# Down projections with the folded weight pairs placed two by two, and the ring's low parts made ahead of the inner weight sums

## The chip, the cores and the metric

One Trainium2 chip, one core of it. The metric is the device time of one execution in microseconds, as the median of several runs.

## What is computed

Two layers of a transformer on 256 tokens of width 2048, in float32: attention (a sliding window with sinks in the first layer, three gated branches in the second), then a gated feed-forward part with a short convolution. The change touches only the last product of the feed-forward part, which is done once in each layer:

```python
def conv_ffn(h, w_gate, w_up, conv_w, conv_b, w_down):
    a = causal_dwconv(h @ w_gate, conv_w, conv_b)
    return (jax.nn.silu(a) * (h @ w_up)) @ w_down      # w_down: 5632 x 2048
```

## The kernel before

All weights come as one stream of chunks of 128 x 1024 float32 values (`CW`, two tiles of 128 x 512). A ring of `RING = 4` slots holds them. SyncE loads a chunk into `raw`, ScalarE copies it rounded into `whi` (the high part, in a format of fewer bits), VectorE puts the rest `raw - whi` into `wlo` (the low part), and TensorE adds up three products for one full product: high with high, high with low, low with high. A slot is loaded again when its low part has been made.

The down projection multiplies `hid` (256 tokens x 5632, as high and low parts) by `w_down`. The output has four column blocks of 512; two at a time are made by one run of `down_pair`, so there are two runs in each layer and four in the kernel. A run goes over 2 x 22 chunks (`CHF = 22` for each of its two column blocks, `k` 0 and 1) in the order that `down_order` writes out. `DOWN_ORDERS` holds the order of the first run of a layer, with a lead of 4 and 2 plain chunks, and that of the second, with 3 and 1.

A plain chunk takes 12 matmuls (`plain_down`, L980). Nine chunks of each column block (`FOLDED`) are not plain: chunk c of block 0 and chunk c of block 1 stand next to each other as a folded pair. The 2 x 2 tiles of weights and the 2 x 2 tiles of activations of such a pair are multiplied by Winograd's form of Strassen's scheme, with 7 products in place of 8, so with 21 matmuls (`folded_down`, lines L992 to L994 for the three parts of a product). Three of the seven products read the ring directly; they come first. Four read sums of weight tiles, `fold_w`, with high part `fold_w_hi` and low part `fold_w_lo`, four tiles each. There is one buffer for each. Activation sums come from memory into `sums_in`, two buffers, by GpSimd's queue (L858).

What VectorE does for a pair is `fold_split`: a first sum of two tiles at once (L2116), a third and a fourth sum that follow from it (L2120, L2122), the low parts of the ring for the pair (L2124 for half of slot b, L2125 for all of slot a, which releases `lo_ready`), then the low parts of the sums, tiles 0 and 1 (L2127) and tiles 2 and 3 (L2129), which release `fold_w_low`. ScalarE's `fold_split` makes the high parts (L1617, L1618 for the ring, L1620, L1622 for the sums). Behind each pair both engines split two plain chunks (L2087 on VectorE, L1575 on ScalarE).

The waits around it: ahead of the first sum VectorE waits for `fold_used >= 4*(q-1)+2`, that is until TensorE has done the first two of the four products with sums of the pair before (15 of its 21 matmuls), and for both slots of `raw`. Ahead of the third sum it waits for all four. TensorE waits for `lo_ready` ahead of a pair, for `fold_w_low` ahead of its 10th matmul, and again ahead of its 16th. SyncE (`fetch_down`) loads a slot of a pair again when its low parts and all four sums are made. Each engine takes its instructions in the order written.

## Time and profile before

| | us |
|---|---|
| median of 3 runs | 2091.71 |
| lowest, highest | 2091.66, 2092.8 |
| the profiled execution | 2091.4 |
| its span in the trace | 2089.6 |

The profile is of one execution. Its span runs from the first to the last instruction recorded; the execution's own time is 1.8 us more. The engines are TensorE (PE, and PEld for its weight loads), VectorE (DVE), ScalarE (ACT), GpSimd (POOL) and SyncE (SP). The down projections are the stretches from about 749 to 974 us (first layer) and from about 1845 to 2071 us (second layer).

### The profile page before, as it was taken

How to read it: one execution, taken by the hardware profiler on the slowest of the kernel's cores; microseconds unless marked ns; L12 is line 12 of the kernel's file. 1: busy time of each engine (PE TensorE's matmuls, PEld its weight loads, DVE VectorE, ACT ScalarE, POOL GpSimd, SP SyncE). 2: the span in 40 equal slices, each digit the busy share in tenths (PEclk: the TensorE clock that was granted, in tenths of full speed). 3: DMA queues.
4: the chain of work that ended last, by engine and by line, in shares of the span. 5: the costliest groups of instructions: out<-in, count | busy, mean ns of one | idle time of the engine just before them, and what ended most of it. 6: DMA issues, size and time to landing. Idle time of an engine off the chain costs nothing.

```text
span 2089.6 us, 34571 instructions
## 1 busy us (share of the span) xinstructions
PE 2081.1 (100%) x12077; PEld 1785.7 (85%) x12077; DVE 1531.7 (73%) x2364; ACT 1131.4 (54%) x1723; POOL 316.2 (15%) x518
## 2 busy tenths in 40 slices
PE   9999999999999999999999999999999999999999
PEld 9997788888888888888999987888888888888887
DVE  7655687776777788888876655586776776788887
ACT  6675564444444455555656776464444444455554
POOL 4452000000000000000065773000000000000000
PEclk9999999999999999999999999999999999999999
DMA  7444456656556677775673333456656656677674
GB/s 255 147 159 165 153 190 211 201 196 204 192 187 213 202 242 251 231 252 178 235 254 122 102 112 123 157 188 210 204 195 201 194 187 211 204 241 254 232 252 154
DMA packets 119075, 410.80 MB, mean 197 GB/s; under 512 B 15090, under 2 KB 19650, under 8 KB 118466
## 3 DMA queue, kind: packets, MB, share of 16 engines
q1 hardware_dynamic: 108466, 373.63, 53.8%
q0 software_dynamic: 8064, 29.36, 4.5%
q10 hardware_dynamic: 2448, 6.53, 0.9%
q8 instruction: 59, 0.97, 0.2%
q14 instruction: 38, 0.31, 0.1%
HBM read 396.84 MB, written 12.62 MB: 196 GB/s over the span
## 4 chain that ended last, share of the span: by engine, by line
PE 97%; DVE 2%; issue 0%; ACT 0%; DMA 0%; POOL 0%; POOLq 0%; ACTq 0%; DVEq 0%
PE set L874 32%; PE set L878 16%; PE set L980 13%; PE set L1252 10%; PE set L952 8%; PE set L992 3%; PE set L994 3%; PE set L993 3%; PE set L1326 1%; PE set L1094 1%; PE set L1300 1%; PE set L1348 1%; PE set L1126 1%; PE set L1302 0%; PE set L1350 0%; DVE wlo L2087 0%
## 5 line engine op out<-in xcount | busy, mean ns | idle before, releaser
L2087 DVE TENSOR_TENSOR wlo<-raw,whi 128x1024 fp32r<-128x1024 f32 x631 | 775.2, 1236 | 303.0 <-ACT whi L1575 301.5
L874 PE MATMUL set<-hs,whi 128*128 128x512 f32 x2896 | 952.9, 395 | 0.2
L1575 ACT ACTIVATE whi<-raw 128x1024 fp32r<-128x1024 f32 x631 | 660.9, 1056 | 528.8 <-PE set L878 339.2
L878 PE MATMUL set<-hs,wlo 128*128 128x256 f32 x2896 | 682.7, 281 | 0.0
L878 PEld LDWEIGHTS set<-hs,wlo 128*128 128x128 f32 x2896 | 535.0, 188 | 60.0 <-DVE wlo L2087 0.8
L874 PEld LDWEIGHTS set<-hs,whi 128*128 128x128 f32 x2896 | 498.2, 189 | 69.3 <-issue 1.1
L980 PE MATMUL set<-whi,hid 128*128 128x512 f32 x784 | 223.1, 395 | 0.1
L1252 PE MATMUL set<-hs,whi 128*128 128x256 f32 x1280 | 213.3, 287 | 0.1
L1252 PEld LDWEIGHTS set<-hs,whi 128*128 128x128 f32 x1280 | 176.6, 189 | 2.8 <-issue 1.0
L980 PEld LDWEIGHTS set<-whi,hid 128*128 128x128 f32 x784 | 147.1, 188 | 36.5 <-issue 0.9
L952 PE MATMUL set<-whi,os 128*128 128x512 f32 x464 | 133.9, 398 | 0.0
L1252 PE MATMUL set<-hs,wlo 128*128 128x256 f32 x640 | 132.2, 281 | 0.0
L980 PE MATMUL set<-wlo,hid 128*128 128x512 f32 x392 | 125.3, 396 | 0.0
L2190 DVE TENSOR_TENSOR gate_in<-half,set 128x256 f32<-128x256 f32 x176 | 62.3, 417 | 67.3 <-ACT half L1587 67.3
L952 PEld LDWEIGHTS set<-whi,os 128*128 128x128 f32 x464 | 85.6, 188 | 17.8
L1252 PEld LDWEIGHTS set<-hs,wlo 128*128 128x128 f32 x640 | 100.3, 189 | 0.0
L851 POOL DMA_DIRECT2D sums_kept<-sums_both x20 | 11.0, 550 | 577.6 <-DVE sums_both L2755 577.6
L1829 ACT ACTIVATE probs<-scored,neg_max 128x128 f32<-128x128 f32 x192 | 85.2, 448 | 12.1 <-DVE neg_max L2498 12.1
L1587 ACT ACTIVATE half<-set 128x1024 f32<-128x1024 f32 x46 | 47.1, 1025 | 77.7 <-PE set L874 77.7
L848 POOL COPY cw<-conv_sb 128x16 f32 x20 | 40.7, 2034 | 319.7 <-DVE gate L2789 319.7
L980 PEld LDWEIGHTS set<-wlo,hid 128*128 128x128 f32 x392 | 73.6, 188 | 17.4
L797 POOL TENSOR_SCALAR probs<-probs,recip,gates 128x128 f32<-128x128 f32 (+1 forms) x128 | 79.5, 634 | 45.9 <-DVE recip L2532 44.0
(275 smaller groups left out, 2457.8 us busy)
## 6 DMA issues: line engine op xcount, KB each, us to landing
raw<-in_stream SPq DMA_DIRECT2D x703, 512.0 KB, 3.9
sums_in<-sums_kept POOLq DMA_DIRECT2D x36, 512.0 KB, 4.4
sums_kept<-sums_both POOLq DMA_DIRECT2D x20, 512.0 KB, 5.0
gain_rows<-rows ACTq DMA_DIRECT2D x4, 1024.0 KB, 6.9
xT<-in_x SPq DMA_DIRECT2D x8, 256.0 KB, 8.0
out_y<-out_f SPq DMA_DIRECT2D x8, 256.0 KB, 2.4
bo_rows<-rows ACTq DMA_DIRECT2D x1, 768.0 KB, 8.6
wg_raw<-in_w_gates ACTq DMA_DIRECT2D x1, 768.0 KB, 4.4
```

The lines of the kernel that those rows point to most:

```text
L797: ins = nc.gpsimd.tensor_scalar(e, e, r, gates[:, t, c:c + 1], ALU.mult, ALU.mult)
L874: return mm(sets[set_of(u)][:, t, 0:2 * w], whi[:, slot, cols], r, start=first, stop=final)
L878: return mm(sets[set_of(u)][:, t, w:2 * w], wlo[:, slot, cols], r[:, 0:w], start=False, stop=False)
L952: ins = mm(sets[0][:, CK * (k % 2) + t, :], source[:, kt, part], w[:, g % RING, cols], start=kt == 0 and i == 0, stop=final)
L980: ins = mm(sets[0][:, CK * k + t, :], hid[:, CK * c + j, part], w[:, g % RING, cols], start=starts, stop=final)
L992: mm(bank, h_hi, w_hi, start=start, stop=False)
L993: mm(bank, h_hi, w_lo, start=False, stop=False)
L994: return mm(bank, h_lo, w_hi, start=False, stop=stop)
L1252: ins = mm(sets[0][:, banks[t // 2], (t % 2) * S:(t % 2 + 1) * S], w, r[:, S:2 * S] if i == 1 else r[:, 0:S], start=kt == 0 and i == 0 and ...
L1575: A(whi[:, slot, :], raw[:, slot, :], ACT.Copy).then_inc(hi_ready, 1)
L1829: ins = A(probs[:, pair_block % 2, b, h, cols], scored[:, b, h, cols], ACT.Exp, bias=neg_max[:, b, h, t:t + 1], scale=-1.0, accum_out=sums ...
L2087: V.tensor_tensor(wlo[:, slot, :], raw[:, slot, :], whi[:, slot, :].bitcast(F32), ALU.subtract).then_inc(lo_ready, 1)
```

## The change

`down_order` takes the number of plain chunks behind each folded pair from a new table `GAPS` instead of putting two (one of each column block) behind each: none behind the first pair, four behind the second, and so on; the ninth pair follows four plain chunks. In `fold_split` VectorE makes the ring's low parts directly behind the first sum, ahead of the third and fourth sums. The splits of the plain chunks leave `fold_split` and stand in the loop of `down_pair`, on ScalarE and VectorE, so that they follow the new order. A second form of the first sum, for a pair whose slots don't lie side by side, is added; the built program has none of it, since all pairs begin at an even slot.

```diff
--- before.py
+++ after.py
@@ -90,6 +90,7 @@
 BLOCK_SPLITS = (8, 10, 12, 14)
 FIRST_PRODUCTS = 10
 FOLDS = 9
+GAPS = (0, 4, 0, 4, 0, 4, 0, 4)
 FOLDED = tuple(CK * q + 1 for q in range(FOLDS))
 MADE = NF - 1
 PLAIN = [c for c in range(CHF) if c not in FOLDED]
@@ -97,12 +98,15 @@
 
 def down_order(lead):
 
-    order = [(k, c) for k in range(CK) for c in PLAIN[:lead[k]]]
+    left = [PLAIN[:] for _ in range(CK)]
+    order = [(k, left[k].pop(0)) for k in range(CK) for _ in range(lead[k])]
+    k = 0
     for q, c in enumerate(FOLDED):
         order += [(0, c), (1, c)]
-        if q < FOLDS - 1:
-            order += [(k, PLAIN[lead[k] + q]) for k in range(CK)]
-    return order + [(k, c) for k in range(CK) for c in PLAIN[lead[k] + FOLDS - 1:]]
+        for _ in range(GAPS[q] if q < FOLDS - 1 else 0):
+            order.append((k, left[k].pop(0)))
+            k = 1 - k
+    return order + [(k, c) for k in range(CK) for c in left[k]]
 
 
 DOWN_ORDERS = down_order((4, 2)), down_order((3, 1))
@@ -1620,8 +1624,6 @@
                 A(fold_w_hi[:, 0:2], fold_w[:, 0:2], ACT.Copy).then_inc(fold_w_high, 1)
                 act.wait_ge(fold_w_made, 3 * q + 3)
                 A(fold_w_hi[:, 2:4], fold_w[:, 2:4], ACT.Copy).then_inc(fold_w_high, 1)
-                split(g + CK)
-                split(g + CK + 1)
 
             def share_split(u):
 
@@ -1636,7 +1638,9 @@
                     split(g0 + i)
                 for f in range(FOLDS):
                     fold_split(u, f)
-                for i in range(fold_at(u, FOLDS - 1) + RING, done + RING):
+                    for i in range(fold_at(u, f) + CK, fold_at(u, f + 1) if f < FOLDS - 1 else 0):
+                        split(g0 + i)
+                for i in range(fold_at(u, FOLDS - 1) + CK, done + RING):
                     if norm_next and i == done + RING - 1:
                         share_split(u)
                     split(g0 + i)
@@ -2108,27 +2112,30 @@
                 g = first_chunk(u) + fold_at(u, n)
                 a, b = g % RING, (g + 1) % RING
                 w11, w21 = raw[:, a, 0:UNIT], raw[:, a, UNIT:CW]
-                quarters = raw[:, a:a + CK, :].rearrange("p s (j f) -> p (s j) f", j=CK)
+                w12, w22 = raw[:, b, 0:UNIT], raw[:, b, UNIT:CW]
                 if q > 0:
                     dve.wait_ge(fold_used, 4 * (q - 1) + 2)
                 dve.wait_ge(raw_in[a], 16 * (g // RING + 1))
                 dve.wait_ge(raw_in[b], 16 * ((g + 1) // RING + 1))
-                V.tensor_tensor(fold_w[:, 0:2], quarters[:, 2:4], quarters[:, 0:3:2], ALU.subtract).then_inc(fold_w_made, 1)
+                if a + 1 < RING:
+                    quarters = raw[:, a:a + CK, :].rearrange("p s (j f) -> p (s j) f", j=CK)
+                    V.tensor_tensor(fold_w[:, 0:2], quarters[:, 2:4], quarters[:, 0:3:2], ALU.subtract).then_inc(fold_w_made, 1)
+                else:
+                    V.tensor_tensor(fold_w[:, 0], w12, w11, ALU.subtract)
+                    V.tensor_tensor(fold_w[:, 1], w22, w12, ALU.subtract).then_inc(fold_w_made, 1)
+                dve.wait_ge(hi_ready, g + CK)
+                V.tensor_tensor(wlo[:, b, UNIT:CW], raw[:, b, UNIT:CW], whi[:, b, UNIT:CW].bitcast(F32), ALU.subtract)
+                V.tensor_tensor(wlo[:, a, :], raw[:, a, :], whi[:, a, :].bitcast(F32), ALU.subtract).then_inc(lo_ready, CK)
                 if q > 0:
                     dve.wait_ge(fold_used, 4 * q)
                 dve.wait_ge(fold_w_made, 3 * q + 1)
                 V.tensor_tensor(fold_w[:, 2], fold_w[:, 1], w11, ALU.add).then_inc(fold_w_made, 1)
                 dve.wait_ge(fold_w_made, 3 * q + 2)
                 V.tensor_tensor(fold_w[:, 3], w21, fold_w[:, 2], ALU.subtract).then_inc(fold_w_made, 1)
-                dve.wait_ge(hi_ready, g + CK)
-                V.tensor_tensor(wlo[:, b, UNIT:CW], raw[:, b, UNIT:CW], whi[:, b, UNIT:CW].bitcast(F32), ALU.subtract)
-                V.tensor_tensor(wlo[:, a, :], raw[:, a, :], whi[:, a, :].bitcast(F32), ALU.subtract).then_inc(lo_ready, CK)
                 dve.wait_ge(fold_w_high, 2 * q + 1)
                 V.tensor_tensor(fold_w_lo[:, 0:2], fold_w[:, 0:2], fold_w_hi[:, 0:2].bitcast(F32), ALU.subtract).then_inc(fold_w_low, 1)
                 dve.wait_ge(fold_w_high, 2 * q + 2)
                 V.tensor_tensor(fold_w_lo[:, 2:4], fold_w[:, 2:4], fold_w_hi[:, 2:4].bitcast(F32), ALU.subtract).then_inc(fold_w_low, 1)
-                split(g + CK)
-                split(g + CK + 1)
 
             def sum_shares(u):
 
@@ -2166,7 +2173,9 @@
                     split(g0 + i)
                 for f in range(FOLDS):
                     fold_split(u, f)
-                for i in range(fold_at(u, FOLDS - 1) + RING, done + RING):
+                    for i in range(fold_at(u, f) + CK, fold_at(u, f + 1) if f < FOLDS - 1 else 0):
+                        split(g0 + i)
+                for i in range(fold_at(u, FOLDS - 1) + CK, done + RING):
                     if i == fold_at(u, FOLDS - 1) + CK + RING:
                         sum_shares(u)
                     if norm_next and i == done + RING - 1:
```

VectorE at the start of the first down projection, before the change: the first folded pair, its two plain chunks, and what begins the second pair.

```order
L2116 TENSOR_TENSOR fold_w<-raw 128x1024
L2120 TENSOR_TENSOR fold_w<-fold_w,raw 128x512
L2122 TENSOR_TENSOR fold_w<-raw,fold_w 128x512
L2124 TENSOR_TENSOR wlo<-raw,whi 128x512
L2125 TENSOR_TENSOR wlo<-raw,whi 128x1024
L2127 TENSOR_TENSOR fold_w_lo<-fold_w,fold_w_hi 128x1024
L2129 TENSOR_TENSOR fold_w_lo<-fold_w,fold_w_hi 128x1024
L2087 TENSOR_TENSOR wlo<-raw,whi 128x1024 x2
L2116 TENSOR_TENSOR fold_w<-raw 128x1024
L2120 TENSOR_TENSOR fold_w<-fold_w,raw 128x512
```

And now, from the same place on (line numbers have moved: L2122 was L2116, L2127 and L2128 were L2124 and L2125, L2132 and L2134 were L2120 and L2122, L2136 and L2138 were L2127 and L2129):

```order
L2122 TENSOR_TENSOR fold_w<-raw 128x1024
L2127 TENSOR_TENSOR wlo<-raw,whi 128x512
L2128 TENSOR_TENSOR wlo<-raw,whi 128x1024
L2132 TENSOR_TENSOR fold_w<-fold_w,raw 128x512
L2134 TENSOR_TENSOR fold_w<-raw,fold_w 128x512
L2136 TENSOR_TENSOR fold_w_lo<-fold_w,fold_w_hi 128x1024
L2138 TENSOR_TENSOR fold_w_lo<-fold_w,fold_w_hi 128x1024
L2122 TENSOR_TENSOR fold_w<-raw 128x1024
L2127 TENSOR_TENSOR wlo<-raw,whi 128x512
L2128 TENSOR_TENSOR wlo<-raw,whi 128x1024
```

The two low parts of the ring have moved ahead of the third and fourth sums, and the second pair's first sum stands directly behind the first pair's last low part, with its own low parts behind it. The plain chunks of the ring come later; this is VectorE at the end of the second pair:

```order
L2136 TENSOR_TENSOR fold_w_lo<-fold_w,fold_w_hi 128x1024
L2138 TENSOR_TENSOR fold_w_lo<-fold_w,fold_w_hi 128x1024
L2091 TENSOR_TENSOR wlo<-raw,whi 128x1024 x4
L2122 TENSOR_TENSOR fold_w<-raw 128x1024
L2127 TENSOR_TENSOR wlo<-raw,whi 128x512
```

Four plain chunks follow it where there were two, and then the third pair.

TensorE at the end of the first pair, before the change (`set0` and `set1` are the two halves of the accumulators; L980 is a plain chunk, L992 to L994 a folded pair):

```order
L992 MATMUL set0<-fold_w_hi,hid 128x512
L993 MATMUL set0<-fold_w_lo,hid 128x512
L994 MATMUL set0<-fold_w_hi,hid 128x512
L980 MATMUL set0<-whi,hid 128x512 x2
L980 MATMUL set0<-wlo,hid 128x512 x2
L980 MATMUL set0<-whi,hid 128x512 x4
L980 MATMUL set0<-wlo,hid 128x512 x2
L980 MATMUL set0<-whi,hid 128x512 x4
L980 MATMUL set0<-wlo,hid 128x512 x2
L980 MATMUL set0<-whi,hid 128x512 x4
L980 MATMUL set0<-wlo,hid 128x512 x2
L980 MATMUL set0<-whi,hid 128x512 x2
L992 MATMUL set1<-whi,hid 128x512
```

And now, from the same place on (L984 was L980, L996 to L998 were L992 to L994):

```order
L996 MATMUL set0<-fold_w_hi,hid 128x512
L997 MATMUL set0<-fold_w_lo,hid 128x512
L998 MATMUL set0<-fold_w_hi,hid 128x512
L996 MATMUL set1<-whi,hid 128x512
L997 MATMUL set1<-wlo,hid 128x512
L998 MATMUL set1<-whi,hid 128x512
L996 MATMUL set0<-whi,hid 128x512
L997 MATMUL set0<-wlo,hid 128x512
L998 MATMUL set0<-whi,hid 128x512
L996 MATMUL set0<-whi,sums_in 128x512
L997 MATMUL set0<-wlo,sums_in 128x512
L998 MATMUL set0<-whi,sums_in 128x512
```

The 24 matmuls of the two plain chunks no longer stand between the first pair's last product with sums and the second pair's products from the ring.

## Rows read from the trace of the kernel before

**Rows 1.** The page: span, busy, chain, a weight load, issues of the sums.
```profile
span 2089.6 us, 34571 instructions
...
PE 2081.1 (100%) x12077; PEld 1785.7 (85%) x12077; DVE 1531.7 (73%) x2364; ACT 1131.4 (54%) x1723; POOL 316.2 (15%) x518
...
PE 97%; DVE 2%; issue 0%; ACT 0%; DMA 0%; POOL 0%; POOLq 0%; ACTq 0%; DVEq 0%
...
L980 PEld LDWEIGHTS set<-whi,hid 128*128 128x128 f32 x784 | 147.1, 188 | 36.5 <-issue 0.9
...
sums_in<-sums_kept POOLq DMA_DIRECT2D x36, 512.0 KB, 4.4
```

**Rows 2.** By stretches: both down projections, and five us near the end.
```profile
core 0: us, PE busy (x) PEld busy (x) DVE busy (x) ACT busy (x) POOL busy (x), PEclk, DMA share, GB/s
748.00:970.00 222.00, 221.94 (x955) 178.82 (x954) 190.39 (x198) 121.70 (x132) 9.68 (x18) 1.00 0.75 245
1850.00:2070.00 220.00, 219.94 (x945) 177.19 (x944) 190.43 (x197) 122.36 (x133) 8.60 (x16) 1.00 0.71 238
2080.00:2085.00 5.00, 4.32 (x35) 3.85 (x33) 4.03 (x11) 3.64 (x8) 0.00 (x0) 1.00 0.68 207
```

**Rows 3.** Waits: TensorE over the whole span, then weight loads within 748 to 970.
```profile
engine line waited for: us in total, times, longest us
PE set L1168 <- DVE hs L2227: 1.7, 4, 0.5
PE set L1212 <- POOL eps L662: 1.2, 1, 1.2
PE set L1063 <- DVE x_sb L2368: 0.8, 1, 0.8
PE set L1168 <- DVE y L2336: 0.2, 1, 0.2
PE set L1133 <- DVE x_sb L2360: 0.2, 1, 0.2
...
PEld set L980 <- issue: 0.5, 1, 0.5
```

**Rows 4.** In order of time, TensorE's matmuls, one folded pair and two plain chunks.
```profile
start us, us, engine line op out<-in xcount [idle before <-releaser]
...
797.39 0.39 PE L992 MATMUL set<-whi,hid 128*128 128x512 f32 x1
...
800.64 0.39 PE L994 MATMUL set<-fold_w_hi,sums_in 128*128 128x512 f32 x1
800.87 0.40 PE L992 MATMUL set<-fold_w_hi,sums_in 128*128 128x512 f32 x1
...
802.03 0.39 PE L994 MATMUL set<-fold_w_hi,hid 128*128 128x512 f32 x1
802.26 0.63 PE L980 MATMUL set<-whi,hid 128*128 128x512 f32 x2
...
807.86 0.39 PE L992 MATMUL set<-whi,hid 128*128 128x512 f32 x1
```

**Rows 5.** In order of time, VectorE, the next pair and its two plain chunks.
```profile
801.07 1.23 DVE L2116 TENSOR_TENSOR fold_w<-raw 128x1024 f32<-128x1024 f32 x1 [1.10 <-PE set L994]
802.46 0.69 DVE L2120 TENSOR_TENSOR fold_w<-fold_w,raw 128x512 f32<-128x512 f32 x1 [0.16 <-PE set L994]
803.19 0.69 DVE L2122 TENSOR_TENSOR fold_w<-raw,fold_w 128x512 f32<-128x512 f32 x1
803.79 0.69 DVE L2124 TENSOR_TENSOR wlo<-raw,whi 128x512 fp32r<-128x512 f32 x1
804.40 1.22 DVE L2125 TENSOR_TENSOR wlo<-raw,whi 128x1024 fp32r<-128x1024 f32 x1
805.53 1.22 DVE L2127 TENSOR_TENSOR fold_w_lo<-fold_w,fold_w_hi 128x1024 fp32r<-128x1024 f32 x1
806.67 1.22 DVE L2129 TENSOR_TENSOR fold_w_lo<-fold_w,fold_w_hi 128x1024 fp32r<-128x1024 f32 x1
807.80 1.22 DVE L2087 TENSOR_TENSOR wlo<-raw,whi 128x1024 fp32r<-128x1024 f32 x1
```

**Rows 6.** VectorE's waits in the first down projection.
```profile
DVE fold_w L2116 <- PE set L994: 13.3, 13, 1.8
```

**Rows 7.** In order of time, all engines, TensorE's stall and the first folded pair.
```profile
758.92 2.36 DVE L2087 TENSOR_TENSOR wlo<-raw,whi 128x1024 fp32r<-128x1024 f32 x2 [1.01 <-ACT whi L1575]
...
759.60 1.39 PE L980 MATMUL set<-whi,hid 128*128 128x512 f32 x4
...
760.26 0.30 PEld L980 LDWEIGHTS set<-whi,hid 128*128 128x128 f32 x2 [0.46 <-issue]
...
760.83 0.63 PE L980 MATMUL set<-wlo,hid 128*128 128x512 f32 x2
...
761.19 1.22 DVE L2116 TENSOR_TENSOR fold_w<-raw 128x1024 f32<-128x1024 f32 x1
...
765.96 0.40 PE L992 MATMUL set<-whi,hid 128*128 128x512 f32 x1
```

**Rows 8.** In order of time, ScalarE, the same folded pair as rows 5.
```profile
803.91 1.06 ACT L1622 ACTIVATE fold_w_hi<-fold_w 128x1024 fp32r<-128x1024 f32 x1 [0.52 <-DVE fold_w L2122]
...
810.42 0.63 ACT L1617 ACTIVATE whi<-raw 128x512 fp32r<-128x512 f32 x1 [1.24 <-DMA raw<-in_stream]
810.96 1.05 ACT L1618 ACTIVATE whi<-raw 128x1024 fp32r<-128x1024 f32 x1
```

**Rows 9.** One line each: VectorE's duration in ns, least, median, most.
```profile
L2116 DVE TENSOR_TENSOR fold_w<-raw x36: 1218/1226/1227, 761.2 to 2050.2; 128x1024 f32<-128x1024 f32 x36
...
L2124 DVE TENSOR_TENSOR wlo<-raw,whi x36: 682/684/693, 763.8 to 2053.0; 128x512 fp32r<-128x512 f32 x36
...
L2125 DVE TENSOR_TENSOR wlo<-raw,whi x36: 1217/1219/1222, 764.4 to 2053.6; 128x1024 fp32r<-128x1024 f32 x36
```

## The prediction

> **What bounds the kernel now.** The page first: TensorE is busy for 100% of the span and holds 97% of the chain that ended last [rows 1]. So nothing that is taken off another engine can shorten this kernel, unless TensorE waits for it somewhere. The view by stretches says the same of the two places that the change touches: in both down projections TensorE is busy to within 0.06 us of 222 and of 220 us, at a granted clock of 1.00, which is the 2.4 GHz level [rows 2]. The list of TensorE's waits has 4.1 us in the whole kernel, none of them in a down projection (its lines are L980 and L992 to L994); of weight loads it shows one idle place of 0.5 us in the first down projection, and as L980 has 0.9 us of it in the whole kernel, one like it in the second [rows 1, 3]. A better order can therefore win at most about 0.3 us at each of these two places (worked out below), under 0.03%. What is left to ask is whether the new order makes TensorE wait.
>
> For that the reader needs one folded pair in the order of time. TensorE issues the 21 matmuls of a pair in 4.87 us (797.39 to 802.26, 0.232 us each) and the 24 of the two plain chunks in 5.60 us (to 807.86, 0.233 each) [rows 4]. VectorE's row at 801.07 is the first sum of the next pair's weights. The engine stood idle for 1.10 us ahead of it, released by TensorE, and the row starts 0.43 us after the start of the 15th matmul (800.64), the last that reads the first half of `fold_w_hi` and `fold_w_lo` [rows 4, 5]. That is the wait `fold_used >= 4*(q-1)+2`: the sums have one buffer, so a pair's weight sums can't begin before TensorE has used the first two of the pair before. This wait is hard, and it ended last at 13 of the 18 pairs of the first down projection [rows 6]. It costs nothing now because 6 matmuls of the old pair and two plain chunks, 30 x 0.233 = 7.0 us of TensorE, still lie ahead of the new pair; VectorE has the ring's low parts ready 4.55 us after 801.07 (end of the row at 804.40) [rows 5].
>
> **The change, part by part.** No instruction is added or dropped. Three things move.
>
> *The order of chunks.* Of the 32 plain chunks that stood two by two, four now stand behind every second pair and none between the others. `GAPS` has eight gaps, four of them empty, and the order is run four times (two runs for each of two layers): 16 places in the program at which a pair follows a pair. There the cover shrinks from 30 matmuls to 6, or 1.4 us.
>
> *VectorE's order inside a pair.* The two low parts of the ring (were L2124, L2125) now follow the first sum directly. I take t = 0 at the start of the 15th matmul of the first pair of two and go through what VectorE does for the second. From one start to the next it takes 1.14 us behind an operation of 1,024 columns (805.53 to 806.67), 0.61 behind an independent one of 512 (803.79 to 804.40), and 0.73 where the next reads its result (802.46 to 803.19) [rows 5]. First sum: 0.43. Low part of b: 1.57. Low part of a: 2.18, its end 1.22 later, 3.40. That end releases `lo_ready`. How fast TensorE comes back is shown by its one stall: a low part that ends at 760.14 (758.92 + 1.22, the first of two), and four matmuls that take 1.23 us to the next row's start where 0.93 is normal. The delayed one was due at 760.07, it is 0.30 late, so it runs as if started 0.23 behind VectorE's end [rows 7]. Here: 3.63. Unhindered it would start at 7 x 0.233 = 1.63. **First stall: 2.00 us.**
>
> *The inner sums, now behind the low parts.* VectorE: third sum at 3.32 (TensorE's 21st matmul, at 1.40, is over by 1.83, so that wait is covered), fourth at 4.05 with its end at 4.74, low half 0 and 1 at 4.66, its end at 5.88. TensorE has nine matmuls from the ring, so it wants this half at 3.63 + 9 x 0.233 = 5.72 and gets it at 5.88 + 0.23 = 6.11. **Second stall: 0.39 us.** ScalarE's copy of halves 2 and 3 runs from 4.77 for 1.06 us, as at 803.91 [rows 8]; VectorE's last low half runs 5.87 to 7.09, and TensorE wants it six matmuls behind 6.11, at 7.51: covered, with 0.2 us to spare. In VectorE's old order the low part of a would end at 5.00 here (third sum 1.83, fourth 2.56, low parts 3.17 and 3.78), 1.6 us later. So this edit helps, but it can't take the first sum's wait away. At all other pairs it has the 2.0 us and more that the low parts now lie ahead of their use (804.40 + 1.22 against a weight load for 807.86) [rows 4, 5].
>
> *What is queued behind.* Behind VectorE's waiting instruction stand the ring's low parts, for which TensorE waits, and SyncE's refill of the slots, which now waits for the end of the fourth sum (4.74). At 805.62 such a release let two refills go, and ScalarE began on both at 810.42: 4.8 us [rows 5, 8]. Here they land at about 9.5; splitting both takes until about 12; TensorE wants the first behind the pair and two plain chunks, at 8.9 + 5.6 = 14.5. Covered by 2.5 us. The first plain chunk behind the two pairs uses slots refilled long before: its low part starts at 7.01, ends at 8.24, and is wanted about 8.7: covered by 0.4 us. GpSimd's load of the sums waits for the use two pairs back, and lands in 4.4 us [rows 1]; the four plain chunks (11.2 us) lie between: covered.
>
> *Does VectorE catch up?* A round is now two pairs and four plain chunks. VectorE's starts add up to about 6.6 us for a pair and 1.14 for a chunk: 17.8 us [rows 5]. TensorE's round is 2 x (4.87 + 5.60) = 20.9 us, with the stalls 23.3. VectorE has 5.5 us spare, so the first of the next two pairs is ready: ScalarE may fill its slots when two plain chunks are used, at about 14.7, VectorE's low parts end at about 18.1, TensorE wants them at 19.9. The first pairs of two, and the ninth, cost nothing, and each round starts afresh. The start of a down projection, where VectorE comes late (its first sum at 761.19, the pair wanted at 765.96) [rows 7], has the same sequence and the same cover.
>
> **The sum.** 16 x (2.00 + 0.39) = 38.2 us. The two stalls of 0.3 us that were there lie ahead of the first pair and stay. The profiled execution took 2091.4 us (span 2089.6), which becomes 2129.6; the median of the runs stands 0.3 above it: **2129.9 us**, 1.8% slower. The bounds of each term: both stalls together are 5.88 + r - 1.63 - 9 x 0.233, or 2.15 + r, where r is TensorE's return. At once (r = 0) gives 2.15 us a place and 2126 us; a whole weight load of 0.19 more (188 ns, [rows 1]; r = 0.42) gives 2.57 and 2133. I take 0.23, the one such return that the trace measures.
>
> **Rivals.**
> - *The backlog grows.* The cover of 0.2 us (last low half) and of 0.4 us (first plain chunk behind) fails, or two refills at once come late, so that a third wait appears in each round. For it: VectorE is busy for 190 of 222 us and DMA for 0.75 of the time already [rows 2]. Against: 5.5 us spare in a round. At 1 us more for each of 16 rounds: 2146 us. Chance 12%.
> - *Part of the wait is hidden.* The ring's low parts would be made before the first sum's wait ends, and only the inner sums are late. Third sum then at 1.83, fourth 2.56, low half 3.17 to 4.39, TensorE at 4.62 against 3.72: 0.9 us, 16 times, 2106 us. Against it: the order of VectorE shows the first sum ahead of both low parts, and the engine takes its instructions in turn. Chance 8%, with all else between 2100 and 2120.
> - *The clock falls.* The longest waits of TensorE now are 0.8 and 1.2 us [rows 3], and the stretch that holds the first of them stays at 1.00 [rows 2]; none of 2.0 us is shown. If a stall let the clock go to the 1.2 GHz level for the 21 matmuls of the pair that follows, each would take about 0.21 us more (512 columns at either level), 4.5 us for a pair, 72 us in all: 2202 us. Chance 5%.
> - *Not slower.* This needs stalls of under 0.26 us (4.2 us in all, 0.2%). VectorE's chain from the release to the low parts' end would have to take 1.2 us instead of 3.0, and the inner sums to shrink alike; its operations of 1,226, 684 and 1,219 ns vary by under 2% over 36 instances [rows 9]; or if the two pairs didn't stand side by side on TensorE, which the order shows they do. Chance 3%; of this faster 1%, as there is under 1 us to win.
>
> The Trainium skill bears on the third (TensorE: Matmul & The Clock Gate, section "Part 1: The HAM clock gate"): the gate passes half the pulses after the array has been idle for long enough, and all of them when it has been busy again. By that rule the idle places here would decide; the trace has no case as long, so it neither agrees nor disagrees.
>
> **How the numbers follow.** The forecast (stalls of 2.0 to 2.8 us at each of 16 places, 2124 to 2136) has the rest, 72%. About 0.2%, or 4 us, is what a measurement of this kernel can tell from no change. Slower by more: 97%; within: 2%; faster: 1%. The range of 2120 to 2145 holds the forecast with its bounds and half of the first rival; it leaves out the other half, the clock, the not slower, and nearly all of the hidden wait: about 20%.
>
> **What would show it.** In the profile after: TensorE waits for VectorE 16 times at the first matmul of a pair, 2.0 us each, with the ring's low part as releaser, and 16 times at the tenth, about 0.4 us each; VectorE's first sum starts 0.43 us behind the 15th matmul; the two down projections are some 19 us longer each, and all else keeps its length; the clock stays at 1.00. Wrong would be: stalls at the first of two pairs or at plain chunks (backlog), 0.9 us in place of 2.4 (hidden), matmuls spaced by 0.43 us (clock), or gains outside the down projections, for which I see no ground.

## The result, and the profile after

The changed kernel takes 2136.1 us (median of 4 runs, 2134.2 to 2137.9) against 2091.7 us (2091.66 to 2092.8): 1.021 times the time of before, 95% interval 1.0198 to 1.0223, or 44.4 us more. The forecast was 2129.9 us, in a range of 2120 to 2145. The profiled execution took 2137.8 us, 46.4 more than the one of before, and 1.7 above the median of its own kernel; so the parts read from it below add up to some 46 us, not 44.4.

The profile's page for the changed kernel: span, busy shares, the chain that ended last, and one line of matmuls.

```profile
span 2135.8 us, 34571 instructions
...
PE 2094.9 (98%) x12077; PEld 1781.3 (83%) x12077; DVE 1531.3 (72%) x2364; ACT 1125.7 (53%) x1723; POOL 314.0 (15%) x518
...
PE 86%; DVE 8%; DMA 4%; ACT 1%; issue 1%; POOL 0%; SPq 0%; ACTq 0%; POOLq 0%; DVEq 0%
...
L878 PE MATMUL set<-hs,whi 128*128 128x512 f32 x2896 | 952.7, 395 | 0.4 <-ACT whi L1579 0.2
```

TensorE's share is 98% where it was 100, but its part of the chain that ended last fell from 97 to 86% [rows 1]: VectorE has 8 and DMA 4. The line of the gate and up projections has 395 ns and 952.7 us (395 and 952.9 before, when its line was L874), so the loss is not there.

The two down projections by stretches of time, to be held against [rows 2]. They now run from 749 to 996 and from 1868 to 2116 us, 22.1 and 23.0 us longer each (from their first to their last matmul 225.0 before, 247.1 and 248.0 now). That is 45.2 of the 46.2 us by which the span grew.

```profile
core 0: us, PE busy (x) PEld busy (x) DVE busy (x) ACT busy (x) POOL busy (x), PEclk, DMA share, GB/s
748.00:992.00 244.00, 228.91 (x955) 176.47 (x954) 189.47 (x197) 118.89 (x132) 9.68 (x18) 1.00 0.65 223
1867.00:2117.00 250.00, 233.28 (x978) 180.89 (x976) 195.24 (x204) 121.10 (x135) 9.67 (x18) 1.00 0.64 216
```

The clock is 1.00 throughout. The list of weight loads that waited (in all, times, longest) has two lines that were not there [rows 3]:

```profile
engine line waited for: us in total, times, longest us
PEld set L996 <- DVE wlo L2128: 39.4, 26, 2.1
PEld set L996 <- DVE fold_w_lo L2136: 14.8, 29, 0.5
```

The first is the wait at a pair's first matmul, the second that at its tenth. There are 26 and 29 of them where 16 and 16 were forecast. TensorE at the second pair of two, in order of time (start, duration, and in brackets the idle time before and what ended it):

```profile
816.94 0.39 PE L998 MATMUL set<-fold_w_hi,sums_in 128*128 128x512 f32 x1
...
818.33 0.39 PE L998 MATMUL set<-fold_w_hi,hid 128*128 128x512 f32 x1
820.39 0.50 PE L996 MATMUL set<-whi,hid 128*128 128x512 f32 x1 [1.67 <-DVE wlo L2128]
820.73 0.39 PE L997 MATMUL set<-wlo,hid 128*128 128x512 f32 x1
...
822.85 0.50 PE L996 MATMUL set<-fold_w_hi,sums_in 128*128 128x512 f32 x1
823.19 0.40 PE L997 MATMUL set<-fold_w_lo,sums_in 128*128 128x512 f32 x1
...
824.35 0.40 PE L996 MATMUL set<-fold_w_hi,sums_in 128*128 128x512 f32 x1
...
```

The 15th matmul of the first pair starts at 816.94. The 21st (818.33) ought to be followed 0.233 later, and is by 2.06; the next interval is 0.34. Together the place loses 1.93 us. At the tenth (822.85) it loses 0.27 + 0.10 = 0.36. All 16 second pairs show the same two numbers, to within 0.03 us: 16 x 2.29 = 36.6 us. (An idle time of TensorE is given from here on as the interval less the usual 0.233, here 1.83 us; the row's own 1.67 counts from the modelled end of the matmul before.)

VectorE through the same time and on to the first pair of the next two:

```profile
815.62 1.23 DVE L2138 TENSOR_TENSOR fold_w_lo<-fold_w,fold_w_hi 128x1024 fp32r<-128x1024 f32 x1
817.37 1.23 DVE L2122 TENSOR_TENSOR fold_w<-raw 128x1024 f32<-128x1024 f32 x1 [0.53 <-PE set L998]
...
819.11 1.22 DVE L2128 TENSOR_TENSOR wlo<-raw,whi 128x1024 fp32r<-128x1024 f32 x1
820.25 0.69 DVE L2132 TENSOR_TENSOR fold_w<-fold_w,raw 128x512 f32<-128x512 f32 x1
...
821.58 1.22 DVE L2136 TENSOR_TENSOR fold_w_lo<-fold_w,fold_w_hi 128x1024 fp32r<-128x1024 f32 x1
822.79 1.23 DVE L2138 TENSOR_TENSOR fold_w_lo<-fold_w,fold_w_hi 128x1024 fp32r<-128x1024 f32 x1
823.93 4.70 DVE L2091 TENSOR_TENSOR wlo<-raw,whi 128x1024 fp32r<-128x1024 f32 x4
833.78 1.23 DVE L2122 TENSOR_TENSOR fold_w<-raw 128x1024 f32<-128x1024 f32 x1 [5.15 <-DMA raw<-in_stream]
...
835.96 1.22 DVE L2128 TENSOR_TENSOR wlo<-raw,whi 128x1024 fp32r<-128x1024 f32 x1
```

First sum 0.43 us behind 816.94, low part of a ends at 820.33 (t = 3.39), low half 0 and 1 ends at 822.80 (t = 5.86): the forecast had 0.43, 3.40 and 5.88.

VectorE stood idle ahead of this first sum for only 0.53 us: it had just ended the first pair's last low half (815.62 + 1.23). So the wait for TensorE fixes where the first sum starts, but most of the 1.93 us is VectorE's own work behind it: 3.4 us from the 15th matmul to the low part's end, where TensorE would come for it after 1.6. All such waits in the first down projection (us in all, times, longest):

```profile
DVE fold_w L2122 <- PE set L998: 6.9, 8, 1.9
```

Over both down projections they are 1.8 to 1.9 us at the first such place of each of the four runs, where the pair before had its weights early, and 0.5 to 0.6 us at the other twelve, where VectorE had itself been held up by a late load.

VectorE's rows go on with four low parts in a row, and then the engine stands idle for 5.15 us for a DMA: the first sum of the next pair starts at 833.78, and its low part of a ends at 837.18. TensorE wants it earlier:

```profile
836.47 0.63 PE L984 MATMUL set<-whi,hid 128*128 128x512 f32 x2
837.23 0.50 PE L996 MATMUL set<-whi,hid 128*128 128x512 f32 x1
837.57 0.39 PE L997 MATMUL set<-wlo,hid 128*128 128x512 f32 x1
...
839.70 0.50 PE L996 MATMUL set<-fold_w_hi,sums_in 128*128 128x512 f32 x1
```

Here, at a first pair, TensorE loses 0.40 us at the first matmul (0.53 at 837.23, 0.34 behind it) and 0.35 at the tenth. Adding up what lies over 0.233 in all matmul intervals of the 20 pairs that don't follow a pair gives 7.9 us: two of them lose 2.0 and 1.5 us, nine some 0.2 to 0.8, the rest 0.1 or nothing. So 36.6 + 7.9 = 44.5 us of the 45.2 are accounted for, and the second part was not in the sum.

### The profile page after: what moved, and what is told of

Its sections match the earlier page's. It is cut to its first block, busy times and chain, and to the rows that moved or that the text cites. A ratio compares the mean times of both kernels' runs of the same rounds, so it can differ in the third digit from the quotient of the medians.

```text
span 2135.8 us, 34571 instructions
## 1 busy us (share of the span) xinstructions
PE 2094.9 (98%) x12077; PEld 1781.3 (83%) x12077; DVE 1531.3 (72%) x2364; ACT 1125.7 (53%) x1723; POOL 314.0 (15%) x518
## 4 chain that ended last, share of the span: by engine, by line
PE 86%; DVE 8%; DMA 4%; ACT 1%; issue 1%; POOL 0%; SPq 0%; ACTq 0%; POOLq 0%; DVEq 0%
PE set L878 31%; PE set L882 16%; PE set L1256 11%; PE set L984 8%; PE set L956 7%; DMA raw<-in_stream 4%; DVE wlo L2128 1%; PE set L1330 1%; DVE fold_w_lo L2136 1%; PE set L996 1%; PE set L1098 1%; PE set L1304 1%; DVE wlo L2091 1%; PE set L998 1%; PE set L997 1%; PE set L1352 1%
## 5 line engine op out<-in xcount | busy, mean ns | idle before, releaser
L878 PE MATMUL set<-hs,whi 128*128 128x512 f32 x2896 | 952.7, 395 | 0.4 <-ACT whi L1579 0.2
L984 PE MATMUL set<-whi,hid 128*128 128x512 f32 x784 | 220.7, 396 | 0.1
L984 PEld LDWEIGHTS set<-whi,hid 128*128 128x128 f32 x784 | 147.1, 188 | 36.5 <-issue 0.9
L984 PE MATMUL set<-wlo,hid 128*128 128x512 f32 x392 | 125.2, 395 | 0.0
L2122 DVE TENSOR_TENSOR fold_w<-raw 128x1024 f32<-128x1024 f32 x36 | 44.1, 1225 | 87.0 <-DMA raw<-in_stream 73.1
L984 PEld LDWEIGHTS set<-wlo,hid 128*128 128x128 f32 x392 | 73.6, 188 | 17.6
```

The costliest lines, as they stand in the source:

```text
L878: return mm(sets[set_of(u)][:, t, 0:2 * w], whi[:, slot, cols], r, start=first, stop=final)
L984: ins = mm(sets[0][:, CK * k + t, :], hid[:, CK * c + j, part], w[:, g % RING, cols], start=starts, stop=final)
L2122: V.tensor_tensor(fold_w[:, 0:2], quarters[:, 2:4], quarters[:, 0:3:2], ALU.subtract).then_inc(fold_w_made, 1)
```

## The experiments

In the table "over before" is the difference of the medians. "At second pairs" and "at first pairs" are what TensorE's matmul intervals show over 0.233 us at pairs that follow a pair directly and at all others, added up over one profiled execution, to about 0.1 us for each column; values from -0.5 to 0 are rounding of the 0.233 and mean no loss.

| kernel | us | ratio, 95% interval | over before | at second pairs | at first pairs |
|---|---|---|---|---|---|
| changed | 2136.1 | 1.0198 to 1.0223 | 44.4 | 36.6 | 7.9 |
| half the places | 2112.4 | 1.0082 to 1.0116 | 20.6 | 18.3 | 1.2 |
| order alone | 2185.5 | 1.0432 to 1.0467 | 93.7 | 90.7 | -0.3 |
| VectorE's order alone | 2091.1 | 0.9990 to 1.0008 | -0.3 | | -0.5 |
| one and three | 2094.9 | 1.0007 to 1.0025 | 3.5 | | 2.6 |
| sums used twice | 2091.8 | 0.9991 to 1.0011 | 0.1 | -0.3 | -0.3 |
| short loads of sums | 2128.0 | 1.0165 to 1.0193 | 36.6 | 36.5 | -0.4 |
| load of sums later | 2129.4 | 1.0167 to 1.0195 | 37.6 | 36.5 | 0.6 |
| low parts first | 2154.3 | 1.0276 to 1.0310 | 62.5 | 36.1 | 24.5 |
| low parts first at second pairs | 2129.3 | 1.0158 to 1.0190 | 37.5 | 31.3 | 7.1 |

### Half of the places

```diff
-GAPS = (0, 4, 0, 4, 0, 4, 0, 4)
+GAPS = (0, 4, 0, 4, 2, 2, 2, 2)
```

> GAPS is (0, 4, 0, 4, 2, 2, 2, 2): 8 places in the program at which a pair follows a pair, in place of 16. Theory (each such place costs TensorE 2.29 us, and each round of four plain chunks some 0.5 us at the pair behind it, by transfers that come late): 8 x 2.29 + 8 x 0.5 = 22 us over the kernel before, 2114 us (2112 to 2117). Rival (the cost is a backlog that builds up from round to round): less than half, under 2108 us.

2112.4 us, 20.6 over before. The second pairs lose 18.3 us, exactly 8 x 2.29: their cost goes by the number of places, with no backlog. The first pairs behind four chunks lose less than thought, 1.2 us in place of 4. Their part doesn't go by the number of places (1.2 us for 8, 7.9 for 16), and the two largest losses of the changed kernel, 1.5 and 2.0 us, stand behind the third round of a run, which this kernel leaves out. It shows no fixed price for them.

### VectorE's order alone, and the order of chunks alone

VectorE's order alone:

```diff
-GAPS = (0, 4, 0, 4, 0, 4, 0, 4)
+GAPS = (2,) * (FOLDS - 1)
```

> GAPS is (2, 2, 2, 2, 2, 2, 2, 2), which gives the order of chunks of the kernel before; only VectorE's new order of low parts and sums stays. Theory (TensorE has no wait at any pair, and the low parts lie 2.0 us and more ahead of their use): the time of the kernel before within 1 us, 2091 to 2093 us. Rival (VectorE's order changes something by itself, for instance the refill that waits for the fourth sum): off by over 2 us.

2091.1 us: no difference. This half of the change is free where two plain chunks lie between pairs.

The order of chunks alone:

```diff
@@ fold_split of VectorE
-                dve.wait_ge(hi_ready, g + CK)
-                V.tensor_tensor(wlo[:, b, UNIT:CW], ...)
-                V.tensor_tensor(wlo[:, a, :], ...).then_inc(lo_ready, CK)
                 if q > 0:
                     dve.wait_ge(fold_used, 4 * q)
...
                 V.tensor_tensor(fold_w[:, 3], ...).then_inc(fold_w_made, 1)
+                dve.wait_ge(hi_ready, g + CK)
+                V.tensor_tensor(wlo[:, b, UNIT:CW], ...)
+                V.tensor_tensor(wlo[:, a, :], ...).then_inc(lo_ready, CK)
                 dve.wait_ge(fold_w_high, 2 * q + 1)
```

> The new order of chunks, but VectorE makes the ring's low parts behind the third and fourth sums, as before the change. Theory (the first sum waits for TensorE, and the low parts stand behind it in a row): the ring's low parts end 1.6 us later, so the stall at the second pair's first matmul is 1.93 + 1.6 = 3.5 us and the one at the tenth is gone, 56 us in 16 places; the pairs behind the four plain chunks are later by up to 1.5 us too: 2155 to 2175 us, slower than the changed kernel by 19 us at least. Rival (TensorE waits for data of the stream or for the end of VectorE's whole chain, which is as long in either order): 2136 us.

2185.5 us, 10 us above the upper end of what was expected. At the first place the idle time is as expected. TensorE at the second pair of the first two, in order of time:

```profile
774.50 0.50 PE L996 MATMUL set<-whi,hid 128*128 128x512 f32 x1 [3.25 <-DVE wlo L2134]
774.84 0.40 PE L997 MATMUL set<-wlo,hid 128*128 128x512 f32 x1
```

Its interval is 3.64 and the next 0.34, so it loses 3.52 us (3.5 expected), and nothing at the tenth. Later places look like this:

```profile
825.00 0.80 PE L996 MATMUL set<-whi,hid 128*128 128x512 f32 x1 [3.25 <-DVE wlo L2134]
825.59 0.63 PE L997 MATMUL set<-wlo,hid 128*128 128x512 f32 x1
```

The matmuls behind the stall have an interval of 0.43 in place of 0.23. The view by stretches, whose column behind POOL's is the granted clock, shows why: 1.00 up to the first stall's end, 0.50 in a stretch behind the second (800.5 to 803.5) and behind the third (824.9 to 831), which is the 1.2 GHz level. From 831.2 to 840 it is 1.00 again.

```profile
768.00:774.00 6.00, 3.26 (x15) 2.29 (x13) 4.03 (x6) 2.39 (x4) 0.54 (x1) 1.00 0.48 174
...
798.90:800.50 1.60, 1.52 (x6) 1.24 (x7) 1.60 (x3) 1.28 (x2) 0.00 (x0) 0.97 0.36 90
800.50:803.50 3.00, 3.00 (x8) 2.30 (x7) 3.00 (x4) 1.06 (x1) 0.00 (x0) 0.50 0.90 330
821.00:824.90 3.90, 0.75 (x4) 0.27 (x2) 3.70 (x6) 2.72 (x3) 0.54 (x1) 0.92 0.43 131
824.90:831.00 6.10, 6.00 (x14) 4.80 (x15) 5.19 (x6) 2.99 (x4) 0.00 (x0) 0.50 0.74 265
```

The two long intervals alone are 16 x 3.52 = 56.3 us; the other 34.4 us at second pairs are matmuls at half the clock, at 15 of the 16 places, 5 to 13 of them at each. The first place is the one without. At three of the 15 some matmuls ran at full pace first, six of them in the stretch from 798.9 to 800.5, before the clock fell. This is the rival that I had given 5% for the changed kernel. There, TensorE stands idle for 1.8 us at each place, and the clock never fell. The first pairs lose nothing here; TensorE comes to them later, by 1.2 us and more a place, which would cover their late loads, but no kernel tests that.

So the edit to VectorE's order is worth 49 us by the medians once the pairs stand two by two: 1.2 us a place of idle time, and the clock, less the 8 us that the changed kernel loses at first pairs (together 46 us in the two profiles).

### The wait itself

```diff
@@ fold_split of VectorE, ahead of its first wait (ScalarE's copies of the sums are left out likewise)
+                if q % FOLDS in (1, 3, 5, 7):
+                    dve.wait_ge(raw_in[a], 16 * (g // RING + 1))
+                    dve.wait_ge(raw_in[b], 16 * ((g + 1) // RING + 1))
+                    dve.wait_ge(hi_ready, g + CK)
+                    V.tensor_tensor(wlo[:, b, UNIT:CW], ...)
+                    V.tensor_tensor(wlo[:, a, :], ...).then_inc(lo_ready, CK)
+                    dve.wait_ge(fold_w_low, 2 * q)
+                    dve.wait_ge(fold_w_made, 3 * q)
+                    dve.sem_inc(fold_w_made, 3)
+                    dve.sem_inc(fold_w_low, 2)
+                    return
```

> The changed kernel, but the second pair of two makes no weight sums: TensorE multiplies by those of the first pair once more (this leaves out half of the work on the sums, 16 of 36 pairs). TensorE's instructions and their order are unchanged. Theory (the wait for the single buffer of sums is the cost): all 16 x 2.29 us go, the pairs behind plain chunks may keep a few: 2092 to 2100 us. Rival (two pairs in a row cost TensorE time by themselves, or by their transfers): over 2115 us.

2091.8 us, the time of before. TensorE's instructions stand two pairs by two pairs as in the changed kernel, and cost nothing by standing so. With the second pair's sums gone, all of the 44 us are gone, those at first pairs too. The edit takes away the wait and VectorE's and ScalarE's work on the sums behind it, both at once, so it doesn't say how much the wait alone costs.

### One chunk between, three behind

```diff
-GAPS = (0, 4, 0, 4, 0, 4, 0, 4)
+GAPS = (1, 3, 1, 3, 1, 3, 1, 3)
```

> GAPS is (1, 3, 1, 3, 1, 3, 1, 3): one plain chunk between the two pairs, three behind them. Theory: the cover behind the 15th matmul is 6 + 12 matmuls, 4.2 us, against 3.4 us that VectorE needs from there to the end of the ring's low parts; the tenth matmul wants its half at 6.5 us, which is ready at 6.1. No stall at second pairs; the pairs behind three chunks cost 0 to 3 us in all: 2091.5 to 2096 us. Rival (every uneven placement costs, as the backlog grows in proportion): about half of the change's loss, 2110 us or more.

2094.9 us, 3.5 over before, within what was expected but not in the way expected. Of the 16 pairs that follow one chunk ten lose nothing, so 4.2 us of cover can hold against the 3.4 us that VectorE needs. At these ten the first sum starts 0.43 us behind the 15th matmul. The other six lose 0.16 to 0.91 us, 2.8 in all, and there it starts 0.74 to 1.41 us behind; the pairs behind three chunks lose next to nothing. (In this order eight pairs begin at the last slot of the ring and use the second form of the first sum; six of them lose nothing.) VectorE around one of the six, in order of time:

```profile
804.17 1.22 DVE L2122 TENSOR_TENSOR fold_w<-raw 128x1024 f32<-128x1024 f32 x1 [2.58 <-DMA raw<-in_stream]
...
812.43 1.22 DVE L2122 TENSOR_TENSOR fold_w<-raw 128x1024 f32<-128x1024 f32 x1
```

Its first sum for the pair behind three chunks (804.17) waited 2.58 us for a load; the one for the pair behind one chunk (812.43) then starts with no wait, 0.96 us behind the 15th matmul in place of 0.43, and that pair loses 0.47 us. A late load for one pair uses up the cover of the next; at others of the six the pair's own load is late as well.

### What comes late at the first pairs

The first sum at 833.78 waited for a load. ScalarE, in order of time, shows when loads landed: two at 825.0 and 826.3, then the next pair's at 833.7.

```profile
825.02 1.06 ACT L1579 ACTIVATE whi<-raw 128x1024 fp32r<-128x1024 f32 x1 [0.37 <-DMA raw<-in_stream]
826.31 1.06 ACT L1579 ACTIVATE whi<-raw 128x1024 fp32r<-128x1024 f32 x1 [0.23 <-DMA raw<-in_stream]
833.73 0.63 ACT L1621 ACTIVATE whi<-raw 128x512 fp32r<-128x512 f32 x1 [6.35 <-DMA raw<-in_stream]
```

The first two are chunks behind the second pair. The slots of the next pair were let go by the low parts that ended at 825.15 and about 826.3. Issue by issue, the refill of 825.18 landed after 3.3 us, that of 826.31 only after 7.35, at 833.66, and VectorE needs both. The issues of the changed kernel within 824 to 834 us (count, size, median us from issue to landing):

```profile
raw<-in_stream SPq DMA_DIRECT2D x4, 512.0 KB, 7.4
sums_in<-sums_kept POOLq DMA_DIRECT2D x1, 512.0 KB, 7.6
```

And those of the kernel before in a like stretch, 804 to 814:

```profile
raw<-in_stream SPq DMA_DIRECT2D x4, 512.0 KB, 3.8
sums_in<-sums_kept POOLq DMA_DIRECT2D x1, 512.0 KB, 4.5
```

Four low parts in a row let four refills go within 3.5 us, and the second pair's end lets GpSimd load sums in their midst, at 826.20. The first of these five loads is through in 3.3 us; the four that follow share the DMA engines and take 7.4 to 7.6 us, nearly twice as long as in the kernel before. Two kernels test this. One shortens the loads of sums, one moves the one that falls into the burst.

```diff
@@ GpSimd's loads of sums, behind the first two of a layer
-                    pool.dma_start(sums_in[:, q % 2], sums_kept[...])
+                    pool.dma_start(sums_in[:, q % 2, 0, 0:1], sums_kept[...][:, 0, 0:1])
```

> The changed kernel, but all loads of activation sums behind the first two of a layer bring one eighth of their bytes (the products then read old sums: this leaves out data, not instructions). Theory (the pair behind four plain chunks is late because four refills and one load of sums, 2.5 MB, are let go within 3.5 us and share the DMA engines): the burst is shorter by 0.44 MB of 2.5, some 1.3 us, and the 7.9 us lost at such pairs fall to 0 to 4 us: 2129 to 2133 us. Rival (they are late because VectorE or ScalarE is behind): 2136 us, no change.

```diff
@@ GpSimd's loads of sums
+                    n = q % FOLDS
+                    if n in (3, 5, 7):
+                        u = (DN0, DN0 + 2, DN1, DN1 + 2)[q // FOLDS]
+                        pool.wait_ge(hi_ready, first_chunk(u) + fold_at(u, n - 1) + CK)
```

> The changed kernel with all its bytes; GpSimd only lets the load of activation sums that fell into the burst of refills (for the second pair of the next two) wait until ScalarE has split the first pair of those two, that is until the burst has landed. Theory (the lost 7.9 us at first pairs are the sharing of the DMA engines between four refills and this load): the time of the kernel with short loads, 2128 to 2131 us. Rival (in the short loads it was their bytes elsewhere, or GpSimd's queue, that counted): 2134 to 2138 us, as the changed kernel.

36.6 and 37.6 us over before in place of 44.4, so 7.8 and 6.8 us less, and both have next to nothing left at first pairs. The slowest of their ten runs, 2130.6 us, is 3.6 below the fastest of the changed kernel, 2134.2. In the like place the second refill takes 4.97 us with short loads and 5.54 with the load moved, in place of 7.35. The one loss that the second kernel keeps at first pairs, 0.9 us, stands behind the fourth round of a run, whose load of sums the edit doesn't move. VectorE's wait for loads ahead of its first sum in the first down projection (us in all, times, longest), in the changed kernel:

```profile
DVE fold_w L2122 <- DMA raw<-in_stream: 36.7, 8, 5.1
```

The same with short loads:

```profile
DVE fold_w L2126 <- DMA raw<-in_stream: 23.6, 8, 4.0
```

And with the load moved:

```profile
DVE fold_w L2126 <- DMA raw<-in_stream: 22.9, 8, 4.5
```

VectorE waits for 1.6 and 1.7 us less each time. The bytes are the same in the second kernel, so it is their place in time that counts. The second pairs lose 36.5 us in both: with the loads in time VectorE waits for TensorE longer ahead of their first sum (1.6 to 1.9 us at each place with the load moved), and starts it at the same point, 0.43 us behind the 15th matmul.

### Low parts ahead of the wait

```diff
@@ fold_split of VectorE
                 dve.wait_ge(raw_in[a], 16 * (g // RING + 1))
                 dve.wait_ge(raw_in[b], 16 * ((g + 1) // RING + 1))
+                dve.wait_ge(hi_ready, g + CK)
+                V.tensor_tensor(wlo[:, b, UNIT:CW], ...)
+                V.tensor_tensor(wlo[:, a, :], ...).then_inc(lo_ready, CK)
+                if q > 0:
+                    dve.wait_ge(fold_used, 4 * (q - 1) + 2)
```

> The changed kernel, but the ring's low parts stand ahead of the first sum and of its wait for TensorE. Theory: the first stall of a second pair is gone; the first sum still starts 0.43 us behind the 15th matmul, low half 0 and 1 ends 3.96 us later, and the tenth matmul comes 0.86 us late, 16 times 14 us; the pairs behind plain chunks keep some 5 us: 2107 to 2116 us. Rival (the two stalls come from the stream's loads, or from ScalarE): 2130 to 2136 us.

2154.3 us: neither theory nor rival gave this, the theory's upper end by 38 us. VectorE in order of time, at a second pair (from 820.04) and at the next first pair (from 838.00):

```profile
820.04 0.69 DVE L2119 TENSOR_TENSOR wlo<-raw,whi 128x512 fp32r<-128x512 f32 x1 [0.34 <-ACT whi L1622]
...
821.78 1.22 DVE L2125 TENSOR_TENSOR fold_w<-raw 128x1024 f32<-128x1024 f32 x1
...
838.00 0.69 DVE L2119 TENSOR_TENSOR wlo<-raw,whi 128x512 fp32r<-128x512 f32 x1 [6.44 <-ACT whi L1622]
```

ScalarE at the same second pair:

```profile
817.38 1.06 ACT L1626 ACTIVATE fold_w_hi<-fold_w 128x1024 fp32r<-128x1024 f32 x1 [0.46 <-DVE fold_w L2134]
818.34 0.61 ACT L1621 ACTIVATE whi<-raw 128x512 fp32r<-128x512 f32 x1
818.86 1.04 ACT L1622 ACTIVATE whi<-raw 128x1024 fp32r<-128x1024 f32 x1
```

Two things were left out of the expectation. ScalarE makes the second pair's high parts (818.34, 818.86) only behind the first pair's sums, so VectorE's low parts start at 820.04; the first sum, now behind them, starts only at 821.78, and most of the stall moves to the tenth matmul (1.68 us, with 0.61 at the first). And at first pairs, whose loads are late, the sums stand behind low parts that wait for ScalarE: fourteen of these lose 1.0 to 3.2 us each, 24.5 in all. The next kernel keeps the low parts ahead only at second pairs (`ring_low` stands for the wait for `hi_ready` and the two low parts):

```diff
@@ fold_split of VectorE
+                if n in (1, 3, 5, 7):
+                    ring_low()
                 if q > 0:
                     dve.wait_ge(fold_used, 4 * (q - 1) + 2)
...
+                if n not in (1, 3, 5, 7):
+                    ring_low()
```

> Low parts of the ring ahead of the first sum and its wait, but only at the second pair of two; at all other pairs as in the changed kernel. Low parts first at every pair took 2154 us in place of the 2107 to 2116 expected. Theory (there, first pairs lost 24.5 us because their sums queued behind low parts that wait for ScalarE, and second pairs gained nothing because VectorE is still at the first pair's last low half when the low parts could be made): the first pairs' loss goes back to about 8 us, the second pairs lose 1.8 to 2.3 us each, mostly now at the tenth matmul: 2126 to 2136 us. Rival (the low parts could be hidden, as I had reckoned, and the miss came from first pairs alone): 0.9 us a place, 2110 to 2116 us.

2129.3 us, within what was expected: 7.1 us at first pairs, 31.3 at second pairs. The 31.3 are of two kinds: 2.25 to 2.30 us at twelve places, and 0.93 to 1.01 at the first place of each run. At one of the twelve, VectorE's last low half of the first pair,

```profile
814.50 1.23 DVE L2144 TENSOR_TENSOR fold_w_lo<-fold_w,fold_w_hi 128x1024 fp32r<-128x1024 f32 x1
```

ends at 815.73, just ahead of the 15th matmul (815.83), so there was no time left ahead of the wait in which the low parts could be made. At the four first places VectorE would have waited 1.8 us, and there the low parts can be hidden: what is left is the 0.9 us that I had reckoned for the rival with part of the wait hidden.

Whether a second buffer for the sums would help was not tried. An estimate from the waits that such a buffer could take away in the changed kernel: 0.5 us at each of twelve places and 1.8 at each of four, some 14 us of the 36.6 at most, as long as the loads are as late as here. The rest is VectorE's own work, which is longer than the matmuls that lie ahead of its use.

## Why the prediction held, and where it missed

**No gain to be had.** TensorE had no waits to remove, and nothing outside the down projections moved by more than about 1 us. Held.

**The hard wait, and the first stall.** Forecast 2.00 us, measured 1.93 at each of 16 places, released by L2128. The path is as forecast: the first sum starts 0.43 us behind the 15th matmul, as read from [rows 4, 5]. What was a little too large is TensorE's return: 820.73 - 0.23 = 820.50 is 0.17 us behind the low part's end, where the one stall of before gave 0.23 [rows 7]. The kernel without the second pair's sums shows that the wait and the work on the sums behind it are the whole cause. I called the wait hard, and it does fix the start of the chain at all 16 places; but VectorE is idle in it for only 0.5 us at twelve of them. The stall is in the main the length of its chain from there on, 3.4 us against 1.6.

**The second stall.** Forecast 0.39, measured 0.36. Both together 2.29 against 2.39, 36.6 us against 38.2.

**The last low half.** It ended at 824.02; TensorE took it at 824.35 with no gap. The cover of 0.2 us held, and so did that of the plain chunks, which show no wait behind a second pair.

**VectorE catches up, so first pairs cost nothing.** This step failed. They cost 7.9 us. VectorE's work was rightly reckoned, it is idle for 5 us in a round; but I took 4.8 us for two refills that go out at once and never worked out when the next pair's two refills land. I had the next pair's low parts end at 18.1, in time for 19.9; they end 20.24 us behind the 15th matmul (837.18 - 816.94). Their slots come free behind the first two of four low parts in a row, so the second slot's refill shares the DMA engines with two more and a load of sums, and takes 7.35 us. The two kernels with the sums' load shortened or moved give back 7.8 and 6.8 us. I had named late refills in the first rival, at 12% and 1 us a round; they came at 0.5 us a round, and half of that rival was in the range. The terms that I did price give 2128.3 us with their measured sizes; the forecast is off by 6.2 us because two terms are off in opposite ways, 1.6 us too much and 7.9 too little.

**The clock.** It stayed at 1.00 as forecast. The reason given then, that no row shows an idle time as long, was weak; the kernel with the order alone shows that the danger was real. Idle for 3.4 us at a place, TensorE fell to the 1.2 GHz level at 15 of 16 places, and lost 34 us more by it. That is 2.3 us a place, half of what the rival had, as 5 to 13 matmuls were slow and not all 21; the size of one was right, 0.43 in place of 0.233. By the Trainium skill (TensorE: Matmul & The Clock Gate, section "Part 1: The HAM clock gate") idle time drops the clock to half and activity brings it back; the trace of that kernel agrees, with 0.50 granted from 824.9 to 831 and 1.00 from 831.2 to 840, and the trace of the changed kernel shows that 1.8 us of idle time at each of 16 places doesn't do it.

**Not slower.** No kernel in which pair follows pair and the sums are made came near it; the nearest, with half of the places, is 20.6 us over before.

## What to carry to other kernels

Before moving work that shares a single buffer closer together, add up the consumer's work between the release of the buffer and the next use, and hold it against the producer's chain from the release on. Here 1.4 us stood against 3.4, and 4.2 us was nearly enough. Look also at how long the producer really stands idle in the wait: only that much could a second buffer give back (here an estimate of 14 us of 36.6), the rest is the length of its chain. Then do the same sum for the transfers: work that frees its slots in a row lets all refills go close together, and a load that is wanted soon takes as long as the burst that it stands in.

## What the runs showed of the hardware

- VectorE, waiting on one of TensorE's matmuls, starts 0.43 us behind that matmul's start; TensorE runs as if resumed 0.17 us behind the end of the VectorE operation that it waited for (16 places of the changed kernel, about 0.01 us apart).
- Sixteen idle times of 1.8 us in the changed kernel left the clock at 1.00. Idle times of 3.4 us in the kernel with the order alone dropped it to 0.50 at 15 of 16 places, three times only after four to six matmuls had run again at full pace. The slow matmuls behind them cost 34.4 us beside 56.3 for the idle times.
- 512 KB loads landed in 3.3 to 4.5 us when one or two were under way (kernel before, 804 to 814), and in 7.4 to 7.6 us when four were (changed kernel, issues of 826.2 to 828.7); three together, without the load of sums, took 5.5 to 5.7 us (load of sums later).
